# Main x tiles brought in with features on partitions, the token norm applied to results, and weights stored in load order

### Which function is being tuned?

```python
def rmsnorm(x, g):
    x32 = x.astype(jnp.float32)
    y = x32 * lax.rsqrt(jnp.mean(x32 * x32, axis=-1, keepdims=True) + RMS_EPS)
    return (y * g.astype(jnp.float32)).astype(x.dtype)

def gla_layer(h, s0, g_norm, w_in, w_gate_up, b_gate, g_onorm, w_out):
    B, L, _ = h.shape
    xn = rmsnorm(h, g_norm)
    proj = xn @ w_in
    q, k, v, r, glow = jnp.split(proj, [...], axis=-1)
    logg = jax.nn.log_sigmoid((glow @ w_gate_up + b_gate).astype(jnp.float32)) / GLA_GATE_TEMP
    ...
    o, S = gla_chunked(q, k, v, logg, s0)
    o = rmsnorm(o, g_onorm.reshape(GLA_HEADS, GLA_DV))
    o = o.reshape(B, L, GLA_VALUE_DIM).astype(h.dtype) * jax.nn.silu(r)
    return h + o @ w_out, S.astype(s0.dtype)
```

### Which lines change?

The host lays the main tiles out with features on partitions. VectorE multiplies such a tile by the norm weight straight from the loaded f32 tile (`XTM`), ScalarE squares it in place (`SQM`), VectorE sums over the 16 feature blocks (`RED`), and one f32 matmul with a matrix of ones per group of three tiles adds over partitions (`RBX`). ScalarE turns the sums into the factors (`RSX`), and VectorE makes from them a scaled `glowT` and a column of factors per tile, `rs1` (`NORM`). The factor is then applied where results leave PSUM. The transposes of the main tiles are gone. Every weight is stored in HBM in the order in which one load reads it. The scores of a tile, the values, the keys and the output gate take the scale from `rs1`. The core of the diff:

```diff
+    xt_d = din("xt", [9, 128, 16, 128]); xst_d = din("xst", [128, 16, 32])
...
-    w_in_a = din("w_in_a", [D, 6160]); w_out_a = din("w_out_a", [D, D])
-    w_kv = din("w_kv", [D, 512]); w_in_b = din("w_in_b", [D, 4096]); w_out_b = din("w_out_b", [D, D])
+    w_in_a = din("w_in_a", [14, 128, 16, 512]); w_out_a = din("w_out_a", [4, 128, 16, 512])
+    w_kv = din("w_kv", [1, 128, 16, 512]); w_in_b = din("w_in_b", [8, 128, 16, 512]); w_out_b = din("w_out_b", [4, 128, 16, 512])
...
-        xbm = A.alloc([128, D], BF16)
+        ssq = [A.alloc([128, 416], F32) for _ in range(2)]
+        rsb = A.alloc([128, 416], F32)
+        onesx = A.alloc([128, 128], F32)
...
-            WL.append((("v", h), [(w_in_a[:, 2048 + 512 * h:2048 + 512 * (h + 1)], 0)], ("pv", h, 9)))
-            WL.append((("qk", h), [(w_in_a[:, 256 * h:256 * (h + 1)], 0), (w_in_a[:, 1024 + 256 * h:1024 + 256 * (h + 1)], 256)], ("qk", h, 2, 3)))
-            WL.append((("r", h), [(w_in_a[:, 4096 + 512 * h:4096 + 512 * (h + 1)], 0)], ("r", h, 9)))
+            WL.append((("v", h), w_in_a[h], ("pv", h, 9)))
+            WL.append((("qk", h), w_in_a[4 + h], ("qk", h, 2, 3)))
+            WL.append((("r", h), w_in_a[8 + h], ("r", h, 9)))
...
-                freed[b] = ("glow", ph, c)
-
-            def XU(n):
-                if n < 10:
-                    XTR("m", n, slotT(n), xbm)
-                if n in (3, 6, 10):
-                    GLOW("m", n // 3 - 1, xT)
+                freed[b] = ("glow", "p", c) if ph == "p" else ("norm1", "g", c)
+
+            def RBX(c):
+                e.wait_ge(*at("ss1", "m", CTILES[c][-1]))
+                b = pick("tr", "rb", "m", c)
+                e.matmul(psum[b][:, 0:CHUNKS[c][1]], lhsT=onesx[:, :], rhs=ssq[c % 2][:, 0:CHUNKS[c][1]], start=True, stop=True).then_inc(*done("rb", "m", c))
+                freed[b] = ("rs", "l", "m", c)
...
                 if h == 0 and dc == 0:
-                    e.wait_ge(*at("glow", "m", c))
+                    e.wait_ge(*at("norm1", "g", c))
...
-                    if i < 2:
+                    if h == 0 and i == 0:
+                        GLOW("m", 2, xT)
+                        RBX(2)
+                    dc = i if h else i - 1
+                    if 0 <= dc < 2:
                         for c in range(3):
-                            LG(h, i, c)
+                            LG(h, dc, c)
...
             PM(0, 0, 4)
-            XU(0)
             PLG(2, (1,))
             PM(0, 4, 8)
             PKN(1)
             PS(0)
-            XU(1)
             PKTP(2, 0, 0, 16)
             PLG(3, (0,))
-            XU(2)
             PKTP(2, 1, 0, 16)
             PLG(3, (1,))
-            XU(3)
             PM(1, 0, 4)
-            XU(4)
             PM(1, 4, 8)
+            GLOW("m", 0, xT)
+            RBX(0)
             PKN(2)
             PS(1)
-            XU(5)
             PKTP(3, 0, 0, 16)
-            XU(6)
             PKTP(3, 1, 0, 16)
             PM(2, 0, 4)
-            XU(7)
             PM(2, 4, 8)
+            GLOW("m", 1, xT)
+            RBX(1)
             PKN(3)
             PS(2)
-            XU(8)
             PM(3, 0, 4)
-            XU(9)
             PM(3, 4, 8)
-            XU(10)
             PS(3)
...
             def SQM(n):
-                if n < 10:
-                    SQ("m", n, slotT(n), xf[n % 2], xbm, ss1, rs1)
+                e.wait_ge(*at("xT", "m", n, 1))
+                w = 16 * slotT(n)
+                act(xf[n % 2][:, 0:w], xf[n % 2][:, 0:w], AF.Square).then_inc(*done("ss", "m", n))
+
+            def RSX(c):
+                n = CHUNKS[c][1]
+                e.wait_ge(*at("rb", "m", c))
+                if c:
+                    e.wait_ge(*at("norm1", "s", c - 1))
+                act(rsb[:, 0:n], psum[BANK["rb", "m", c]][:, 0:n], AF.Ln, scale=1.0 / D, bias=EPS).then_inc(*done("rs", "l", "m", c))
+                e.wait_ge(*at("rs", "l", "m", c))
+                act(rsb[:, 0:n], rsb[:, 0:n], AF.Exp, scale=-0.5).then_inc(*done("rs", "m", c))
...
+                    if h == 0 and i % 3 == 0 and i < 9:
+                        e.wait_ge(*at("norm1", "r", i // 3))
...
-                        act(v_s[:, i, :], psum[BANK["v", h, i]][:, :], AF.Copy).then_inc(*done("v", h, i))
+                        act(v_s[:, i, :], psum[BANK["v", h, i]][:, :], AF.Copy, scale=rs1[:, i:i + 1]).then_inc(*done("v", h, i))
...
+                if h == 0:
+                    RSX(2)
+                    V(1)
...
-                    act(kdn[:, 3 * c:3 * c + 3, :], psb[BANK["kn", h, c]][:, 0:768].rearrange("p (a b) -> p a b", b=256), AF.Copy).then_inc(*done("kdn", h, c))
+                    for t in range(3):
+                        ins = act(kdn[:, 3 * c + t, :], psb[BANK["kn", h, c]][:, 256 * t:256 * t + 256], AF.Copy, scale=rs1[:, 3 * c + t:3 * c + t + 1])
+                    ins.then_inc(*done("kdn", h, c))
...
             PEG(3, 1)
+            PEL(3)
+            RSX(0)
+            PKN(2)
             SQM(4)
-            glow("m", 0, glowT)
+            PS(1)
             SQM(5)
-            PEL(3)
-            PKN(2)
-            PS(1)
+            RSX(1)
+            PKN(3)
             SQM(6)
+            PS(2)
             SQM(7)
-            glow("m", 1, glowT)
             SQM(8)
-            PKN(3)
-            PS(2)
             SQM(9)
-            glow("m", 2, glowT)
             PS(3)
...
+            def XTM(n):
+                T = slotT(n)
+                e.wait_ge(*at(XF["m", n], "m", n))
+                gb = gvec[:, 0, :].unsqueeze(2).broadcast_to([128, 16, T])
+                tt(xT[:, :, n * 128:n * 128 + T], xf[n % 2][:, 0:16 * T].rearrange("p (k t) -> p k t", t=T), gb, ALU.mult).then_inc(*done("xT", "m", n, 1))
+
+            def RED(n):
+                T = slotT(n)
+                c = min(n // 3, 2)
+                e.wait_ge(*at("ss", "m", n))
+                if n == 6:
+                    e.wait_ge(*at("rb", "m", 0))
+                o = n * 128 - CHUNKS[c][0]
+                e.reduce_sum(out=ssq[c % 2][:, o:o + T], in_=xf[n % 2][:, 0:16 * T].rearrange("p (k t) -> p t k", t=T), axis=AX.X).then_inc(*done("ss1", "m", n))
+
+            def NORM(c):
+                tmp = ssq[c % 2]
+                e.wait_ge(*at("rs", "m", c))
+                e.wait_ge(*at("glowmm", "m", c))
+                for j, t in enumerate(CTILES[c]):
+                    T = slotT(t)
+                    ins = tt(glowT[0:16, t * 128:t * 128 + T], psum[6 + c % 2][32 * j:32 * j + 16, 0:T], rsb[0:16, j * 128:j * 128 + T], ALU.mult)
+                ins.then_inc(*done("norm1", "g", c))
+                ib = ident[:, :].unsqueeze(1).broadcast_to([128, 3, 128])
+                tt(tmp[:, 0:384].rearrange("p (a b) -> p a b", b=128), rsb[:, 0:384].rearrange("p (a b) -> p a b", b=128), ib, ALU.mult).then_inc(*done("norm1", "s", c))
+                e.wait_ge(*at("norm1", "s", c))
+                e.reduce_sum(out=rs1[:, 3 * c:3 * c + 3], in_=tmp[:, 0:384].rearrange("p (a b) -> p a b", b=128), axis=AX.X).then_inc(*done("norm1", "r", c) if c < 2 else done("norm1", "q", c))
+                if c == 2:
+                    e.wait_ge(*at("norm1", "q", 2))
+                    tt(tmp[:, 0:128].rearrange("p (a b) -> p a b", b=32), rsb[:, 384:416].unsqueeze(1).broadcast_to([128, 4, 32]),
+                       ident[:, :].rearrange("p (a b) -> p a b", b=32), ALU.mult).then_inc(*done("norm1", "s9"))
+                    e.wait_ge(*at("norm1", "s9"))
+                    e.reduce_sum(out=rs1[:, 9:10], in_=tmp[:, 0:128], axis=AX.X).then_inc(*done("norm1", "r9"))
+                    e.wait_ge(*at("norm1", "r9"))
+                    e.wait_ge(*at("cst2", "last"))
+                    e.tensor_scalar(out=segr[0:32, :], in0=segm[0:32, :], scalar1=rs1[0:32, 9:10], scalar2=None, op0=ALU.mult).then_inc(*done("norm1", "r", 2))
...
-                    mb = glac[:, 0, :].unsqueeze(1).broadcast_to([128, 3, 128])
-                    ins = tt(scm[:, 3 * c:3 * c + 3, :], psum[b][:, 0:384].rearrange("p (a b) -> p a b", b=128), mb, ALU.mult)
+                    for t in range(3):
+                        i = 3 * c + t
+                        ins = stt(scm[:, i, :], psum[b][:, 128 * t:128 * t + 128], rs1[:, i:i + 1], glac[:, 0, :], ALU.mult, ALU.mult)
...
-            scale_m(0)
+            e.memset(onesx[:], 1.0).then_inc(*done("norm1", "one"))
+            XTM(0)
             for q in range(4):
                 MTe(0, q)
-            XT_m(0)
+            XTM(1)
             pscan(2, 0)
             MTe(0, 4)
             MTe(0, 5)
             pscan(2, 1)
             MTe(0, 6)
             MTe(0, 7)
-            XT_m(1)
-            scale_m(2)
+            RED(0)
+            RED(1)
             for dc in range(2):
                 pkd(2, 0, dc)
-            XT_m(2)
             for dc in range(2):
                 pkd(2, 1, dc)
+            XTM(2)
             pscan(3, 0)
-            XT_m(3)
             MTe(1, 0)
-            scale_m(4)
+            XTM(3)
```

(135 more changed lines are left out.)

16 lines of the change are left out of this document (4 added, 12 removed).

### Where does the old version spend its time?

One profiled execution on the slowest core, in us unless ns is written; L12 is line 12 of the kernel. 1 busy time (PEld: TensorE's weight loads), 2 busy tenths in 40 slices (PEclk: granted clock), 3 DMA queues, 4 the chain that ended last, 5 costly groups with the idle time before them and its releaser, 6 DMA issues.

```text
span 1247.4 us, 23572 instructions; the slowest of 8 cores (1236.6 to 1247.4 us)
## 1 busy us (share of the span) xinstructions
PE 1205.7 (97%) x8450; PEld 649.9 (52%) x8450; DVE 582.0 (47%) x992; ACT 562.6 (45%) x1148; POOL 96.7 (8%) x131
## 2 busy tenths in 40 slices
PE   2899999999999999999999999999999999999997
PEld 2465674554464455445544454556655555554443
DVE  3466451135424622561365555532256555667255
ACT  4575435156416631752363334421146464767223
POOL 0100110001000100010001111100000000000000
PEclk9899999999999999999999999999999999999999
DMA  8898692442744673485329998636534545457944
GB/s 205 211 168 181 134 142 73 68 68 98 124 69 68 145 128 56 95 177 78 69 68 219 203 188 188 136 57 126 78 58 68 94 69 96 69 122 170 168 160 177
DMA packets 110936, 151.89 MB, mean 122 GB/s; under 512 B 5352, under 2 KB 84776, under 8 KB 108600
## 3 DMA queue, kind: packets, MB, share of 16 engines
q0 software_dynamic: 83776, 87.60, 43.0%
q1 hardware_dynamic: 26488, 62.12, 16.5%
q10 hardware_dynamic: 560, 0.66, 0.1%
HBM read 193.58 MB, written 29.10 MB: 179 GB/s over the span
## 4 chain that ended last, share of the span: by engine, by line
PE 92%; DMA 5%; ACT 1%; issue 1%; DVE 1%; SPq 0%; POOL 0%; DVEq 0%; ACTq 0%; POOLq 0%
PE ps L352 30%; PE ps L750 17%; PE ps L527 10%; PE ps L681 9%; PE ps L422 3%; PE ps L446 3%; DMA sb_wbuf<-w_in_a 3%; DMA arena<-xw 2%; PE ps L353 2%; PE ps L365 2%; PE ps L790 2%; PE ps L458 2%; PE ps L763 1%; PE ps L544 1%; PE ps L550 1%; PE ps L359 1%
## 5 line engine op out<-in xcount | busy, mean ns | idle before, releaser
L1207 DVE TENSOR_TENSOR arena<-ps,arena 128x512 f32<-128x512 f32 (+8 forms) x344 | 194.4, 569 | 433.2 <-PE ps L528 151.1
L844 ACT ACTIVATE arena<-arena 128x512 bf16<-128x512 f32 (+8 forms) x363 | 265.0, 750 | 269.7 <-DVE arena L1207 202.7
L352 PE MATMUL ps<-sb_wbuf,arena 128*128 128x512 bf16 (+1 forms) x1590 | 360.8, 379 | 0.0
L844 ACT ACTIVATE arena<-ps 128x512 bf16<-128x512 f32 (+8 forms) x343 | 176.6, 552 | 323.1 <-PE ps L353 101.5
L352 PEld LDWEIGHTS ps<-sb_wbuf,arena 128*128 128x128 bf16 (+1 forms) x1590 | 151.8, 98 | 182.2 <-issue 7.4
L750 PE MATMUL ps<-arena,sb_wbuf 128*128 128x384 bf16 (+1 forms) x1440 | 230.0, 313 | 0.0
L750 PEld LDWEIGHTS ps<-arena,sb_wbuf 128*128 128x128 bf16 x1440 | 138.4, 98 | 82.9 <-issue 11.9
L527 PE MATMUL ps<-arena,sb_wbuf 128*128 128x384 bf16 (+1 forms) x720 | 128.1, 330 | 0.0
L681 PE MATMUL ps<-sb_wbuf,arena 128*128 128x512 bf16 x540 | 123.3, 379 | 0.2 <-DVE arena L1207 0.2
L1207 DVE TENSOR_TENSOR arena<-ps,sb_gvec 128x512 bf16<-128x512 bf16 (+4 forms) x142 | 104.7, 777 | 37.2 <-PE ps L366 24.3
L1207 DVE TENSOR_TENSOR arena<-arena 128x1024 bf16<-128x1024 bf16 (+4 forms) x121 | 74.1, 618 | 56.4 <-ACT arena L844 52.1
(11 more groups left out here) (123 smaller groups left out, 860.8 us busy)
## 6 DMA issues: line engine op xcount, KB each, us to landing
sb_wbuf<-w_in_a POOLq DMA_DIRECT2D x24, 1024.0 KB, 14.3
arena<-xw SPq DMA_DIRECT2D x16, 1024.0 KB, 10.4
sb_wbuf<-w_in_b POOLq DMA_DIRECT2D x16, 1024.0 KB, 13.3
sb_wbuf<-w_in_a POOLq DMA_DIRECT2D x20, 512.0 KB, 17.0
arena<-xw SPq DMA_DIRECT2D x36, 256.0 KB, 6.6
arena<-st_in SPq DMA_DIRECT2D x16, 512.0 KB, 12.5
ssamp<-arena SPq DMA_DIRECT2D x16, 512.0 KB, 3.6
sb_wbuf<-w_out_a POOLq DMA_DIRECT2D x8, 1024.0 KB, 16.0
```

The costliest lines, as they stand in the source:

```text
L352: e.matmul(psum[b][:T, 0:nco], lhsT=xTt[:, k, c0:c0 + T], rhs=wt[:, k, wc:wc + nco], start=k == 0, stop=False)
L844: return e.activation(out=out, in_=in_, func=func, **kw)
L1207: return e.tensor_tensor(out=out, in0=in0, in1=in1, op=op)
```

### How fast was the old version?

| | |
|---|---|
| time, median of 3 runs | 1246.66 us (1246.65 to 1248.78) |
| the profiled execution's own time | 1248.94 us |
| its span, slowest core | 1247.4 us (cores: 1236.6 to 1247.4 us) |
| TensorE matmuls busy | 1205.7 us (97%) |
| VectorE busy | 582.0 us (47%) |
| ScalarE busy | 562.6 us (45%) |
| chain that ended last | PE 92%, DMA 5%, all else 3% |
| queue of the weight loads | 83776 packets, 87.60 MB, 43.0% of 16 engines |
| a load of one x tile (1024 KB) | 10.4 us from issue to landing, median |
| a load of half a weight block (1024 KB in bf16) | 14.3 us (`w_in_a`), median |

### Did it help?

The kernel now needs 1.2% more time.

The changed kernel is slower: 1262.75 us (median of 4 runs, 1261.4 to 1266.37 us), beside 1246.95 us for the kernel before on the same chip. The ratio is 1.0123, with a 95% interval of 1.0108 to 1.0138.

What follows compares the result with a forecast made beforehand. The prediction took TensorE to bound the kernel (matmuls fill 97% of the span). Its sum was 1246.7 - 7 (transposes) - 2 (weight wait) + 3 (new waits) = 1240.7 us; it predicted 1240.5 us, range 1234 to 1247 us.

Steps and rivals of the forecast that it cites:

- The transposes lie on TensorE's path: Before the heads, about 72 to 195 us: transposes removed, 8.5 us; ones-matmuls added, 1.5 us; net 7 us less.
- The wait for weights shrinks: TensorE's weight wait at 97.82 us, 2.73 us plus slow matmuls after it, shortens through contiguous weights: 2 us gained.
- VectorE gets 15 us more work: Main tiles on VectorE: two passes of about 2.35 us per full tile, 15 us more, 20 with column scales.
- 3 us of new waits: Before the heads: VectorE's added work and later x loads cost 3 us, mostly before last sums and one state product.
- The heads stay bound by TensorE: In the heads: TensorE remains the bound, split copies and masks fall on idle engines; no time added.
- The way to the other side: Main-tile chain, about 17 us a tile, falls behind; TensorE stalls, 12 us, total 1250 us; slower by over 0.2%: 0.08.

### Why was the prediction wrong?

The prediction was 1240.5 us, with a range of 1234 to 1247 us; the change took 1262.75 us against 1246.95 us. The main cause is that TensorE, which had run almost without a gap from the first prefix keys (near 60 us) to the last values of the first head, now waits there: 13.9 us on the slowest core, nearly all for ScalarE and VectorE, where it had waited 3.1 us, and about 5 us more because the matmuls behind the two long waits ran in part at 1.2 GHz. That stretch grew from 157.8 to 168.0 us (mean over the cores). The larger part comes from the order of ScalarE's list. Moving three squares behind the gate functions and the drain, with all work the same, brought the kernel to 1255.55 us and the stretch to 158.7 us; moving two of them alone gave 1253.78 us and 160.7 us. The other part of the early loss is VectorE's long sums: with the order mended and the sum cut to 2 of 16 blocks the kernel took 1244.87 us, 0.9971 of the kernel before (0.9960 to 0.9983), and the stretch 152.7 us. With the short sum alone they took 1258.26 us and 162.9 us. At the second long wait the two limits stood in a row: with the third square moved TensorE no longer waited 4.86 us for ScalarE there, but 5.9 us in three places for VectorE. Behind this stretch another 0.6 us were lost in the heads and 2.8 us after them.

- *The transposes lie on TensorE's path and their removal gives 8.5 us; three f32 matmuls cost 1.5 us.* The first is right as a mechanism: with ScalarE's order mended and the sum cut short the stretch takes 5.1 us less than in the kernel before. The matmuls with ones cost about 2.5 us (0.72 to 1.02 us from start to next start), 1 us more than said.
- *The wait for weights shrinks, 2 us gained.* On the slowest core, which the prediction read, the wait of 2.73 us and the slow 8.60 us (7.07 us now) both vanished, 4.3 us. On the other cores there had been 0 to 2.11 us of wait and no slow matmuls, so the mean gain was 1.2 us. And the layout costs more than that later, which the prediction did not look for. Put alone on the kernel before it took 1250.15 us, a ratio of 1.0015 (1.0000 to 1.0031): the residual x tiles of the output projection landed later, and VectorE waited 2.4 to 5.9 us for them on 7 of 8 cores. Whether the larger packets or the new timing of the loads delays them is not shown.
- *VectorE gets 15 us more work, 20 us with the column scales.* It got 38 us over the whole span. The product was priced well (2.28 us), but the sum was taken as the same pass (2.35 us) and takes 3.66 us, about 12 us more over nine tiles. It reads one element of each of 16 blocks of 512 bytes in turn, the product reads in order. A sum that reads in order is not slower than a product: over 384 elements they took 0.55 and 0.54 us. The Trainium skill, "SBUF — State Buffer", section "Door 1: The DMA port swizzle", says that SBUF serves 16-byte lines and that each access which crosses to a new line pays a penalty. By that rule the sum should be the slower pass, and the trace agrees for 16 blocks (3.66 against 2.28 us). For two blocks it does not: the sum cut to two blocks also jumps 512 bytes at each read and took 0.42 us for 256 elements. With the 0.15 us that a sum of 4 elements took as the fixed part, that is an estimated 1.1 ns an element, as in the sum of 384 elements read in order, against 1.7 ns with 16 blocks. So here jumps among two blocks cost nothing and jumps among 16 did; no run took the 16 blocks in another order.
- *3 us of new waits, mostly before the last sums and at one state product.* This is the step that failed. On the slowest core the waits and the slow matmuls behind them come to about 19 us, where they were 4.6 us before, so some 14 us are new: 5.66 us ahead of the last prefix gates, 4.81 us ahead of the last product of the prefix, 1 us each at a sum and a state product, under 1 us elsewhere, and 5 us of clock. The prediction asked whether VectorE had time, and never followed ScalarE's list. In the kernel before, the square of a main tile needs its load and the transposes of the tile ahead of it, which TensorE itself has then passed; no wait of TensorE for ScalarE there was over 0.34 us. In the changed one it needs VectorE's product, because it overwrites that tile, and so it ties ScalarE to VectorE's place in its own list. At 95 us ScalarE had nothing to do and stood for 15 us at a square, while the exponentials behind it were what TensorE needed. The Trainium skill, "PSUM — Partial Sum Buffer", section "Engine vs sequencer instructions", states that the queues of ScalarE and VectorE are strict first in, first out; the trace agrees (15.03 us idle with work behind), and the kernel with two squares moved shows what it was worth, 9 us.
- *The heads stay bound by TensorE; split copies and masks fall on idle engines.* Nearly right inside the heads (0.6 us more), wrong at their end. The last gate's copies with a scale operand take about 360 ns where they took 265 ns, and the output scaling 407 ns where it took 347 ns. Between the last head and the output projection nothing hides this: TensorE's waits grew from 1.40 us to 1.91 us and were followed by matmuls at the lower clock, 2.2 us in all (42.11 us where it was 39.94 us). With the heads' results left unscaled the two cores without a late residual tile went back to 39.94 us.

  TensorE's timeline there, the longest wait of the kernel before and then the changed kernel:

```profile
664.31 0.33 PE L365 MATMUL ps<-sb_ident,arena 128*128 128x128 bf16 x3 [1.25 <-DVE arena L1207]
```

```profile
673.28 0.33 PE L368 MATMUL ps<-sb_ident,arena 128*128 128x128 bf16 x3 [0.41 <-DVE arena L1224]
...
675.16 0.48 PE L368 MATMUL ps<-sb_ident,arena 128*128 128x128 bf16 x3 [1.50 <-DVE arena L1224]
...
675.54 1.49 PE L681 MATMUL ps<-sb_wbuf,arena 128*128 128x512 bf16 x3
```

- *The way to the other side: the chain of load, product, square and sum through two buffers falls behind, 12 us, 1250 us.* The size of the stalls was nearer to the truth than the sum was, and the second long wait did begin with a late load (VectorE waited 4.43 us for it). The first did not: VectorE came to that tile at 107.72 us without a wait for its load, which had started at 93.7 us (the two loads of that time took 5.2 us, median). And no core waited for weights behind the value load that was held back.

Open: how the 16-block sum at full length would do with another order of reads, whether the product of tile 2 could stand ahead of the decays in VectorE's list instead, and whether residual loads issued earlier would take back what the weight layout costs. None of these was tried.

### What carries over to other kernels?

When a change gives an operation a new input, look at its place in its own engine's list: everything behind it now waits for that input too, and a PSUM drain behind it passes the wait on to TensorE even where the engine is idle half the time. Price a strided reduction by a row with the same stride and the same number of blocks, not by an elementwise pass of the same size. A wait read on the slowest core need not be there on the others: look at all of them before you count it as a gain. Where TensorE has no gaps, count a new wait with the slow matmuls that follow it, and do not take one experiment that gives little as proof that its cause was none: a second limit may stand right behind the first.

### What did the runs show of the hardware that was not expected?

- A sum over 16 blocks of 128x2048 f32, read with a stride of 512 bytes, takes 3.66 us on VectorE; the elementwise product over the same tile, in order, takes 2.28 us. A sum over only 2 such blocks (256 elements) took 0.42 us and a sum read in order (384 elements) 0.55 us; less the 0.15 us of a sum of 4 elements, that is about 1.1 ns an element for both (an estimate), against 1.7 ns with 16 blocks.
- A wait of about 5 us on TensorE cost another 2 to 2.5 us behind it: 112 matmuls took 14.3 to 14.9 us instead of 12.4 us. A wait of 1.15 us ahead of 28 of them did not slow them (3.22 us). The granted clock was 1.00 (2.4 GHz) before the 5.66 us wait, 0.50 (1.2 GHz) from 112.7 to 117 us behind it, and 1.00 again from 120 us.
- With weights stored in load order the weight queue had 14784 packets instead of 83776 and a share of 34.4% instead of 43.0% of the DMA engines, for the same bytes, and yet with that layout alone the tiles of the other queue landed later in the output projection (medians of 8.9 to 14.3 us over the cores, 6.8 to 8.3 us before).
- A scale operand from SBUF made a ScalarE copy of 32x128 about 90 ns longer (357 against 265 ns), and one of 128x512 too (687 against 597 ns).
